# Layer 0 of a two-layer trunk: part of its products multiplied as plain float32, and its helpers rearranged

## The edit

Only layer 0 changes. The first X unit and the first two O units are multiplied as plain float32 straight from their raw buffer, and so are the gate products, whose weights now have a place of their own; none of them is split any more. Layer 0 has a chain of 12 units of its own with three raw buffers. GpSimd gives up its squares, subtractions and driven products; VectorE takes squares and driven products, two blocks in one instruction. The products by the gain ahead of exp and tanh move into ScalarE's activations (scale and bias). The softplus polynomial is spread between the subtractions of the first activations, and two table loads and the split of the first feed-forward weights change their place.

```diff
@@ memory @@
+        gate_w = [Region(split_at + 4 * (3072 * g + 2048)).sb(name, [P, 1024])
+                  for g, name in enumerate(("gate_w_a", "gate_w_i"))]
@@ helpers @@
+        R_X, R_Y, R_O, R_UNITS = 0, 4, 8, 12
+        R_PLAIN = (R_X, R_O, R_O + 1)
+        R_SPLIT = [u for u in range(R_UNITS) if u not in R_PLAIN]
+        def r_raw(u):
+            return raw[:, :, :].rearrange("p a n -> p (a n)")[:, 2048 * (u % 3):2048 * (u % 3 + 1)]
+        def r_load(sp, u, w, c):
+            if u >= 3:
+                if u - 3 in R_PLAIN:
+                    sp.wait_ge(S("r_used"), u - 2)
+                else:
+                    sp.wait_ge(S("r_lo_ready"), r_no(u - 3) + 1)
+            sp.dma_start(r_raw(u)..., src_cols(w, c, 256)).then_inc(S(f"r_landed{u % 3}"), 16)
+        def plain_products(pe, u, banks2, x, block_ready):
+            w = r_raw(u).rearrange("p (k n) -> p k n", k=KD)
+            for k in range(KD):
+                block_ready(k)
+                for j, bank in enumerate(banks2):
+                    last = pe.matmul(bank[:, 0:T], w[:, k, P * j:P * (j + 1)], x[:, k, :], start=k == 0,
+                                     stop=k == KD - 1)
+            last.then_inc(S("r_used"), 1)
@@ gpsimd @@
-            for k in range(1, KD, 2):
-                pool.tensor_tensor(y_gate[:, k, :], h[:, k, :], h[:, k, :], ALU.mult)
-            for g in range(2):
-                pool.tensor_tensor(gate_weights(w_lo, g), gate_weights(raw, g), gate_weights(w_hi, g), ALU.subtract)
-            for k in range(KD):
-                pool.tensor_tensor(b_lo[:, k, :], x_conv[:, k, :], b_hi[:, k, :], ALU.subtract)
-            for k in range(N_BLOCKS):
-                pool.tensor_tensor(gate_i[:, k, :], tanh_z[:, k, :], gate_i[:, k, :], ALU.mult)
@@ scalar @@
+            act.activation(small[:, 2:3], eps, ACT.Exp)
-            (a_hi straight from h with the gain as scale; w_hi of unit X0; conv_hi; gate weights' hi)
+            (normed = h * gain, then norm_hi(a_hi))
-                act.activation(decay[:, ks, :], tanh_z[:, ks, :], ACT.Exp, scale=-1.0)
-                act.activation(gate_r[:, ks, :], decay[:, ks, :], ACT.Square)
-                act.activation(tanh_z[:, ks, :], tanh_z[:, ks, :], ACT.Tanh)
+                for k in (2 * u, 2 * u + 1):
+                    act.activation(decay[:, k, :], gate_r[:, k, :], ACT.Exp, scale=sp_t[:, 3, k:k + 1],
+                                   bias=sp_t[:, 3, k:k + 1])
+                for k in (2 * u, 2 * u + 1):
+                    act.activation(tanh_z[:, k, :], gate_r[:, k, :], ACT.Tanh, scale=sp_t[:, 7, k:k + 1],
+                                   bias=sp_t[:, 7, k:k + 1])
+                act.activation(gate_r[:, ks, :], decay[:, ks, :], ACT.Square)
@@ vector @@
-            zeds(u)     # tanh_z = gate_r * gain + gain, 8 instructions
-            scan, mix and b_lo of block k, k - 1, k - 2 in turn, with lo_of(U_O) and y_evacuate(3) after block 3
+            drive(3); r_lo(dve, R_Y + 3)
+            driven(0); driven(1); scan(0); y_evacuate(2); driven(2); scan(1); driven(3)
+            mix(0); scan(2); mix(1); scan(3); mix(2); y_evacuate(3); mix(3)
+            (b_lo of two blocks at a time)
+            r_lo(dve, R_O + 2); o_add(0); r_lo(dve, R_O + 3); o_add(1); o_add(2)
+            lo_of(dve, U_F); o_add(3); lo_of(dve, U_F + 1)
@@ tensor @@
-                        three(pe, B[4 + (2 * k + g) % 4][:, 0:T], gate_weights(w_hi, g)[:, cols],
-                              gate_weights(w_lo, g)[:, cols], b_hi[:, k, :], b_lo[:, k, :], True, True)
+                        pe.matmul(B[4 + (2 * k + g) % 4][:, 0:T], gate_w[g][:, P * k:P * (k + 1)],
+                                  x_conv[:, k, :], start=True, stop=True)
-            two_products(pe, 0, B[0:2], a_hi, a_lo, first_unit_ready)
+            plain_products(pe, R_X, B[0:2], normed, first_unit_ready)
-            pe.wait_ge(S("y_evacuated"), 4)
-            residual_tensor(pe, "n1", "o_added", U_O, 4, 1, ...)
+            pe.wait_ge(S("y_evacuated"), 3)
+            for q in range(2):
+                pe.wait_ge(S("y_evacuated"), 3 + q)
+                plain_products(pe, R_O + q, B[2 * q:2 * q + 2], gate_r, lambda k: pe.wait_ge(S("mixed"), k // 2 + 1))
+            o_sums(0)
+            r_blocks(R_O + 2, B[0:2], b_hi, b_lo)
+            o_sums(1)
+            r_blocks(R_O + 3, B[2:4], b_hi, b_lo)
+            o_sums(2)
+            o_sums(3)
```

More of the change, by code:

```diff
@@ L377, in trunk @@
         KIND = {}
-        for first, n, kind in ((U_X, 8, 2048), (U_O, 4, 2048), (U_F, KF, 2048), (U_W2, 8, 11 * 256),
+        for first, n, kind in ((U_F, KF, 2048), (U_W2, 8, 11 * 256),
                                (U_KV, 1, "kv_down"), (U_Q, 1, 3072), (U_H, 4, "heads"), (U_AO, 4, 2048)):
@@ L832, in _ @@
                 .then_inc(S("router_landed"), 16)
-            for u in range(U_X + 2, U_Y):
-                load_256(sp, u, u % 2, w_in_v, D + 256 * u)
+            r_load(sp, R_X + 3, w_in_v, D + 768)
             for q in range(4):
-                load_256(sp, U_Y + q, (U_Y + q) % 2, w_in_v, 256 * q)
+                r_load(sp, R_Y + q, w_in_v, 256 * q)
             for q in range(4):
-                load_256(sp, U_O + q, (U_O + q) % 2, w_out_v, 256 * q)
-            with sp.Fori(0, KF // 2) as i:
+                r_load(sp, R_O + q, w_out_v, 256 * q)
+            sp.wait_ge(S("r_used"), R_O + 2)
+            load_256(sp, U_F, 0, f1_v, 0)
+            sp.wait_ge(S("r_lo_ready"), len(R_SPLIT))
+            load_256(sp, U_F + 1, 1, f3_v, 0)
+            with sp.Fori(1, KF // 2) as i:
                 load_256(sp, U_F + 2 * i, U_F % 2, f1_v, 256 * i)
@@ L924, in _, with scaled @@
             act.wait_ge(S("pool_set"), 1)
+            act.activation(small[:, 2:3], eps, ACT.Exp)
+            act.wait_ge(S("params_landed"), 16)
+            def scaled(k):
+                act.wait_ge(S(f"h_landed{k // 2}"), 16)
+                act.activation(normed[:, k, :], h[:, k, :], ACT.Copy,
+                               scale=prm("norm_mix", k)).then_inc(S("n0_scaled"), 1)
+            scaled(0)
+            scaled(1)
             act.wait_ge(S("neg_abs_ready"), 1)
             act.activation(sp_t[:, 1, :], sp_t[:, 0, :], ACT.Exp).then_inc(S("exp_lam"), 1)
+            scaled(2)
+            scaled(3)
             norm_table(act)
[L928 to L942, removed]
+            for k in range(4, KD):
+                scaled(k)
+            norm_hi(act, "n0", KD, a_hi)
             norm_std(act, "n0", KD, B[7])
+            r_hi(act, R_X + 1)
+            r_hi(act, R_X + 2)
             def first_tap(u):
@@ L979, in mixed_hi, with o_squares @@
             def mixed_hi(u):
[L980 to L984, removed]
-            first_tap(0)
[L986 to L990, removed]
+                ks = slice(2 * u, 2 * u + 2)
+                act.wait_ge(S("mixed"), u + 1)
+                act.activation(b_hi[:, ks, :], gate_r[:, ks, :], ACT.Copy).then_inc(S("mixed_hi"), 1)
+            def o_squares(q):
+                for k in (2 * q, 2 * q + 1):
+                    act.wait_ge(S("o_added"), k + 1)
+                    norm_square(act, "n1", k, h[:, k, :])
+            act.wait_ge(S("z_gain_ready"), 1)
+            first_tap(0)
+            r_hi(act, R_X + 3, (0,))
             first_tap(1)
-            hi_of(act, U_X + 3, (1,))
-            conv_hi(0)
-            hi_of(act, U_Y, (0,))
+            r_hi(act, R_X + 3, (1,))
+            r_hi(act, R_Y, (0,))
             first_tap(2)
-            hi_of(act, U_Y, (1,))
+            r_hi(act, R_Y, (1,))
             gate_tanh(0)
-            conv_hi(1)
             decays(0)
-            hi_of(act, U_Y + 1, (0,))
+            r_hi(act, R_Y + 1, (0,))
             first_tap(3)
-            hi_of(act, U_Y + 1, (1,))
+            r_hi(act, R_Y + 1, (1,))
             gate_tanh(1)
-            conv_hi(2)
             decays(1)
-            conv_hi(3)
-            hi_of(act, U_Y + 2)
+            r_hi(act, R_Y + 2)
             gate_tanh(2)
+            decays(2)
             gate_tanh(3)
-            decays(2)
             decays(3)
-            hi_of(act, U_Y + 3)
+            r_hi(act, R_Y + 3)
             for u in range(4):
@@ L1016, in _ @@
                 act.activation(tanh_z[:, ks, :], gate_r[:, ks, :], ACT.Sqrt, scale=0.25).then_inc(S("mult_ready"), 1)
[L1017 to L1027, removed]
+            for u in range(4):
+                gelu(u)
+            for u in range(4):
+                mixed_hi(u)
+            r_hi(act, R_O + 2)
+            r_hi(act, R_O + 3)
+            norm_table(act)
+            o_squares(0)
+            o_squares(1)
+            act.wait_ge(S("r_used"), R_O + 3)
+            hi_of(act, U_F)
+            o_squares(2)
+            o_squares(3)
+            act.wait_ge(S("r_used"), R_UNITS)
+            hi_of(act, U_F + 1)
             norm_std(act, "n1", KD, B[7])
@@ L1181, in _ @@
```

(122 more changed lines are left out.)

130 lines of the change are left out of this document (67 added, 63 removed).

## The program it belongs to

```python
def rg_lru(x, w_a, b_a, w_i, b_i, lam):
    gate_r = sigmoid(einsum('btnc,ncd->btnd', xb, w_a) + b_a)   # 8 blocks of 128 x 128
    gate_i = sigmoid(einsum('btnc,ncd->btnd', xb, w_i) + b_i)
    log_a = -LRU_C * gate_r * softplus(-lam)
    a = exp(log_a)
    mult = sqrt(-expm1(2.0 * log_a))
    u = mult * (gate_i * x)
    ...                                    # h[t] = a[t] * h[t-1] + u[t]

def recurrent_mixer(h, w_in, conv_w, conv_b, w_a, b_a, w_i, b_i, lam, w_out):
    proj = h @ w_in                        # 1024 -> 2048
    y_gate = gelu(proj[..., :1024])
    x_rnn = causal_depthwise_conv(proj[..., 1024:], conv_w, conv_b)   # 4 taps
    x_rnn = rg_lru(x_rnn, w_a, b_a, w_i, b_i, lam)
    return (x_rnn * y_gate) @ w_out

h = h + recurrent_mixer(rmsnorm(h, g), ...)
h = h + swiglu(rmsnorm(h, g), w1, w3, w2)  # 1024 -> 2816 -> 1024
```

## The kernel as it stood

| | us |
|---|---|
| median of 3 runs | 1541.44 (1541.29 to 1544.45) |
| profiled execution | 1542.61 |
| its span in the profile | 1540.8 |
| TensorE busy | 1465.5 (95%) |
| VectorE busy | 1211.0 (79%) |
| ScalarE busy | 1011.5 (66%) |
| GpSimd busy | 37.2 (2%) |

### Profiler output for the unedited kernel

One profiled execution on the slowest core, in us unless ns is written; L12 is line 12 of the kernel. 1 busy time (PEld: TensorE's weight loads), 2 busy tenths in 40 slices (PEclk: granted clock), 3 DMA queues, 4 the chain that ended last, 5 costly groups with the idle time before them and its releaser, 6 DMA issues.

```text
span 1540.8 us, 22575 instructions
## 1 busy us (share of the span) xinstructions
PE 1465.5 (95%) x8032; PEld 1239.9 (80%) x8032; DVE 1211.0 (79%) x1432; ACT 1011.5 (66%) x1302; POOL 37.2 (2%) x45
## 2 busy tenths in 40 slices
PE   7978999987989899999999999999999999999995
PEld 6978999976768788888888888888888888888884
DVE  7866455366663798898898889889889889888985
ACT  5745554344553677777777777777777777777774
POOL 2210000000110000000000000000000000000000
PEclk9999999988998799999999999999999999999998
DMA  7444556551321499999999989989999999999990
GB/s 212 131 125 128 181 173 205 167 195 35 133 83 42 144 376 369 323 348 366 346 345 375 363 316 358 373 323 353 375 326 350 365 345 341 360 374 319 363 367 29
DMA packets 208905, 416.16 MB, mean 270 GB/s; under 512 B 7632, under 2 KB 63440, under 8 KB 208848
## 3 DMA queue, kind: packets, MB, share of 16 engines
q1 hardware_dynamic: 208704, 415.35, 76.3%
q10 hardware_dynamic: 144, 0.06, 0.0%
HBM read 414.33 MB, written 1.05 MB: 270 GB/s over the span
## 4 chain that ended last, share of the span: by engine, by line
PE 88%; DVE 6%; ACT 3%; issue 1%; DMA 1%; DVEq 0%; ACTq 0%
PE bank L684 21%; PE bank L682 21%; PE bank L683 20%; PE bank L393 6%; PE bank L394 6%; PE bank L395 6%; PE bank L615 2%; PE bank L596 2%; DVE x_conv L1248 1%; PE bank L436 1%; DVE w_lo L371 1%; PE bank L1624 1%; ACT w_hi L363 1%; PE bank L1607 1%; PE bank L1608 1%
## 5 line engine op out<-in xcount | busy, mean ns | idle before, releaser
L577 DVE TENSOR_TENSOR m_lo<-m_raw,m_hi 128x1024 fp32r<-128x1024 f32 x672 | 790.1, 1220 | 110.4 <-ACT m_hi L571 109.4
L571 ACT ACTIVATE m_hi<-m_raw 128x1024 fp32r<-128x1024 f32 x672 | 674.5, 1053 | 242.7 <-PE bank L684 242.7
L682 PE MATMUL bank<-m_hi,xe_hi 128*128 128x512 f32 x896 | 358.1, 400 | 1.8 <-DVE xe_lo L746 1.8
L684 PE MATMUL bank<-m_hi,xe_lo 128*128 128x512 f32 x896 | 354.9, 396 | 0.0
L683 PE MATMUL bank<-m_lo,xe_hi 128*128 128x512 f32 x896 | 354.3, 395 | 0.0
L684 PEld LDWEIGHTS bank<-m_hi,xe_lo 128*128 128x128 f32 x896 | 168.6, 188 | 40.4
L682 PEld LDWEIGHTS bank<-m_hi,xe_hi 128*128 128x128 f32 x896 | 168.8, 188 | 40.1 <-DVE xe_lo L746 1.9
L683 PEld LDWEIGHTS bank<-m_lo,xe_hi 128*128 128x128 f32 x896 | 168.8, 188 | 38.9
L371 DVE TENSOR_TENSOR w_lo<-raw,w_hi 128x1024 fp32r<-128x1024 f32 (+5 forms) x113 | 134.4, 1225 | 76.5 <-ACT w_hi L363 75.2
L363 ACT ACTIVATE w_hi<-raw 128x1024 fp32r<-128x1024 f32 (+4 forms) x112 | 113.1, 1055 | 108.3 <-PE bank L395 101.7
L682 PE MATMUL bank<-m_hi,gt_hi 128*128 128x512 f32 x448 | 177.7, 397 | 1.0 <-DVE gt_lo L740 1.0
(11 more groups left out here) (233 smaller groups left out, 1489.3 us busy)
## 6 DMA issues: line engine op xcount, KB each, us to landing
m_raw<-in_moe_w SPq DMA_DIRECT2D x336, 1024.0 KB, 6.6
raw<-in_ffn_w SPq DMA_DIRECT2D x22, 1024.0 KB, 5.3
raw<-in_ffn_w SPq DMA_DIRECT2D x8, 1408.0 KB, 6.2
raw<-in_rnn_w_in SPq DMA_DIRECT2D x7, 1024.0 KB, 5.4
raw<-in_rnn_w_out SPq DMA_DIRECT2D x4, 1024.0 KB, 5.3
raw<-in_attn_w_out SPq DMA_DIRECT2D x4, 1024.0 KB, 5.4
raw<-in_q_w_up SPq DMA_DIRECT2D x4, 576.0 KB, 5.5
raw<-in_kv_w_up SPq DMA_DIRECT2D x4, 512.0 KB, 4.4
```

The costliest lines, as they stand in the source:

```text
L571: act.activation(m_hi[:, u % SPLIT, cols], m_raw[:, u % RAW, cols], ACT.Copy).then_inc(S("m_hi_ready"), 1)
L577: dve.tensor_tensor(m_lo[:, u % SPLIT, cols], m_raw[:, u % RAW, cols], m_hi[:, u % SPLIT, cols].bitcast(F32), ALU.subtract).then_inc(S("m_ ...
L682: pe.matmul(o, xh, wh, start=first, stop=False)
L684: return pe.matmul(o, xl, wh, start=False, stop=last)
```

## A guess before measuring

The prediction took layer 0's waits to run mostly through VectorE up to about 80 us, with TensorE the limit after the change. It summed 9 us up to the last Y unit and 5 us from plain output units to 1527.5 us, range 1521 to 1534.5.

## On the chip

| | before | after |
|---|---|---|
| median, us | 1542.57 (4 runs, 1541.29 to 1544.45) | 1528.55 (4 runs, 1525.92 to 1530.53) |
| span of the profiled execution, us | 1540.8 | 1524.1 |
| first product of unit X0, us | 16.04 | 9.21 |
| last Y product ends, us | 79.81 | 69.05 |
| last O product ends, us | 116.18 | 100.88 |

The account below looks back on a forecast made before the run.

Parts of the forecast that it names:

- That layer 0 only shifts the rest: Feed-forward part, starting at 123.86 us before: whatever layer 0 saves or loses shows only as a shift of it.
- Plain products 6 us dearer on TensorE: Three units of 16 products and 16 gate products: 0.46 us each plain against 0.37 us split, about 6 us dearer.
- The prediction feared the low clock: Strongest way to slower: plain products on the path, worse order, idle gaps keeping TensorE at low clock; near 1546 us, slower 0.04.
- VectorE's path 13 us shorter, of which 8 us from the convolution without GpSimd: VectorE in layer 0: 7.3 us of subtractions removed, 8 us off 24 convolution steps, about 4 us of work back.
- The first product 5 us earlier, the last Y product 9 us earlier: TensorE in layer 0: first product about 5 us earlier, last Y unit done near 71 us instead of 80 us.
- TensorE became the limit: Layer 0 up to the Y units: with VectorE's path some 13 us shorter, TensorE becomes the limit.
- The third buffer removes one DMA wait near 20 us: Layer 0's loads: the third buffer takes out a DMA wait near 20 us; no size of its own given.
- 5 us from plain O units that no longer wait for their split: O units of layer 0: the plain ones no longer wait for their split, gaining another 5 us.
- Some of the 14 us that gates and O units idled stays: Idle time before unit O and the gates, 14 us before: some stays, as the last mixed blocks wait for scans.
- A tail near 8 us: From the last output unit to the feed-forward: the time stays near 8 us.
- The sum: Whole kernel: 9 + 5 = 14 us earlier, 1527.5 us, range 1521 to 1534.5.

## Looking back

### Why the prediction was right, and where its terms were off

The main cause of the 14 us: TensorE's idle gaps in layer 0. They added up to 26.3 us ahead of the first feed-forward product before the change and to 11.5 us after it, and that product came 15.0 us earlier (108.89 against 123.86 us). Several parts of the change close gaps of their own. In the order that the changed kernel has on each engine they pay only together with the third raw buffer: with two buffers the time was 1541.3 us, 0.9988 of the time before.

- **That layer 0 only shifts the rest** held: after the first feed-forward product the kernel took 1416.9 us before and 1415.2 us after, within what untouched code scattered in other runs.
- **Plain products 6 us dearer on TensorE.** A plain product took 0.46 us as predicted, the first X unit's 16 of them 7.35 us. The cost was real but hardly seen: without its gaps TensorE took 97.6 us up to the feed-forward before and 97.4 us after, because it also left the low clock. Before, it was granted 0.50 at 8 to 12 us and at 84 to 88 us, which with a third such stretch cost it about 4.6 us (an estimate from the spacing of its products); after, it was granted 1.00 throughout until about 107 us. The sum had no term for this. The prediction feared the low clock for the changed kernel; it went the other way. The Trainium skill (TensorE: Matmul & The Clock Gate, Terms) has the gate pass half or all of the clock; the 0.50 and 1.00 here agree.
- **VectorE's path 13 us shorter, of which 8 us from the convolution without GpSimd.** Up to the last Y product VectorE was busy for 65.8 us before and 53.0 us after, 12.8 us less. The convolution steps went from 18.1 to 11.0 us in all, 7.1 us. GpSimd does stretch VectorE: with the gate products split again and GpSimd subtracting, six convolution steps took 6.96 us against 2.81 us alone. But GpSimd's mere activity is a small part of the outcome: with ten subtractions that nobody reads put beside the convolution the feed-forward came 1.6 us later and the median did not move. With the whole gate path put back (rounding, GpSimd's subtraction, three products) it came 5.0 us later, though VectorE lost nearly the same in both (busy for 57.6 and 58.1 us up to the last Y product). That speaks for the handovers and ScalarE's extra work weighing more than the contention; no run has them without GpSimd.
- **The first product 5 us earlier, the last Y product 9 us earlier.** 6.8 us (9.21 against 16.04) and 10.8 us (69.05 against 79.81). TensorE became the limit as said: from its first X product to the last Y product it idles 2.2 us in all, against 6.3 us before. Two parts give the start. With the softplus chain back in one piece ahead of the squares the first X unit started 6.8 us later and the feed-forward 4.0 us later (1532.4 us); with the first X unit split again it started 3.4 us later, the unit behind it 3.8 us later, and the feed-forward 2.0 us later. In both runs TensorE had no gap left up to the last Y product. So a late start is paid for in full but for 2 to 3 us, most of it the gaps that it fills; what it costs is not a fixed share.
- **The third buffer removes one DMA wait near 20 us.** This step was wrong as it was told. The wait is still there: ScalarE stood idle for 5.71 us for a load that landed at 22.62 us before, and for 5.62 us for one that landed at 25.82 us after. It now falls on the fourth X unit instead of the third, and costs TensorE nothing, because the third is in its buffer at 16.3 us. The buffer's value was not seen either. With two buffers the third X unit landed after 24 us, TensorE waited 3.6 us for it and the last Y product came 4.4 us later. Not foreseen were 9.5 us more in the O units: a split unit frees its raw buffer at the subtraction, a plain one only when it is multiplied, so the load of the last O unit could not start before 89.5 us. ScalarE rounds that unit ahead of the squares that TensorE waits for, and TensorE idled 9.4 us. With two buffers and the first two O units split, the 9.5 us shrank to 2.5 us, what the split costs with three buffers too. But that run also puts the squares ahead of the rounding: by an estimate from the rows (the first O results were added at 91.74 us, TensorE went on at 98.87 us) the order alone is worth some 7 us, and how the 9.5 us divide stays open. The same wait is in the changed kernel with three buffers, 1.70 us long: the last O unit's load starts when the first O unit is multiplied, at 77.78 us. The forecast kept its sum because the buffer was there, not because its value was known.
- **5 us from plain O units that no longer wait for their split.** The stretch from the last Y to the last O product shortened by 4.5 us. With the two units split again it was only 2.5 us longer, so the split as such is shown for half of the term; the rest of the 4.5 us lies in the new order of scans, mixes and squares or in the clock, which no run took apart.
- **Some of the 14 us that gates and O units idled stays.** 1.3 us of it did: 0.58 us ahead of one pair of gate products, and 0.75 us ahead of the first O unit, which waits for its mixed block.
- **A tail near 8 us** stayed: 7.7 us before, 8.0 us after.
- **The sum:** 14 us forecast (1527.5 us), 14.0 us measured by the medians (1528.55 us). The parts lay at 9 and 5 us and came at 10.8 and 4.5 us. That the medians meet the forecast so closely is luck: their interval reaches from 11 to 17 us, the first part came out larger than its term, the second rests on its named cause only for half, and the clock was in neither.

The undone parts cost 2.0, 5.0, 2.7, 13.95 and 4.0 us, 27.7 us together, and the change brought 15.0 us. They are not shares of a sum: each was measured with the others in place. Whether a third buffer alone would help the kernel before was not tried.

### What to carry to other kernels

A plain product that reads its weights in place saves the split but holds the load buffer until it is multiplied: look at when each kind of unit frees its slot, add the buffer together with it, and see that no engine's program puts work on the late unit ahead of work that others wait for. Where one engine has few gaps left, read its idle gaps up to a fixed product later on; their sum says what can be gained, and that product's time says more than a median when the rest of the kernel scatters by some us. A part that is worth 2 us can be seen there while the medians overlap.

### What the runs showed of the hardware

- VectorE slows down while GpSimd works beside it. In the kernel with ten subtractions on GpSimd that nobody reads, two of VectorE's weight subtractions took 4.05 us instead of 2.36 us, with GpSimd at work in 3.6 us of them; six convolution steps took 6.96 us instead of 2.81 us in the kernel with the gate products split again, with GpSimd at work in 5.2 us of them. The loss is not spread over the instructions: two of the six steps took 2.63 and 2.51 us and ended 0.30 us after one of GpSimd's subtractions each, the other four took their 0.50 us. Of the two weight subtractions the first, begun 0.46 us before GpSimd, took its usual 1.22 us, the second 2.92 us. It ended 1.08 us after GpSimd's. In these rows a VectorE instruction that meets a GpSimd instruction already running gets its work done only once that one has ended, and one that is itself under way is not slowed; so the loss goes with the length of GpSimd's instructions. In the kernel before, the four scans beside GpSimd's products took 1.23 to 1.30 us each, the four without 0.71 to 0.72 us. This agrees with the Trainium skill (GPSIMD Engine Reference, Specifications), which has the two engines share their SBUF interfaces, with contention for VectorE instructions with two SBUF inputs.
- Idle time at the start is paid for again by the clock. After the warm-up the changed kernel goes straight into the norm's eight sums, at 1.00, in 4.1 us. With the softplus chain ahead, TensorE was idle for 4.5 us first, the clock was granted at 0.50 from 8 to 12 us and 0.65 from 12 to 16 us, and the same sums took 6.4 us. An idle stretch of 3.2 us ahead of the first X unit, when that unit was split again, did the same: 26 of its products started 0.23 us apart instead of 0.125 us.
